# Attention keys padded to 128 rows, and joins finished bank by bank

## The edit

The keys of the two branches are written into a new tile `kz`, one copy for each group, with the 64 rows of the other group set to zero; the score matmul then reads all 128 rows of queries and keys. The zeros are written by GpSimd once for each layer, and each key column block is copied by two ScalarE instructions of 64 rows where there was one of 128. The last two units of a join are both waited for first, and then each bank is completed by itself, with a signal of its own; VectorE waits for each bank.

```diff
--- before.py
+++ after.py
@@ -447,7 +447,7 @@
     wab = M.get(1024, (8, 128))
 
     w1, w2 = M.get(4096, (32, 128)), M.get(256, (2, 128))
-    nqT, kv = M.get(1024, (4, 256)), M.get(1024, (4, 256))
+    nqT, kv, kz = M.get(1024, (4, 256)), M.get(512, (2, 256)), M.get(1024, (2, 2, 256))
     vtok = M.get(560, (2, 280))
     lcb = M.get(4 * 259, (4, 259))
     gl, xc = M.get(1024, (4, 256)), M.get(1024, (4, 256))
@@ -815,21 +815,18 @@
 
         def out_last(b, c_of, ks, sig):
 
-            pair = {}
-            for a in range(2):
-                for k in ks:
-                    if k not in pair:
-                        pair[k] = next_unit()
-                    j, hi, lo = pair[k]
-                    for n in range(2):
-                        e = slice(512 * n, 512 * n + 512)
+            held = [next_unit() for _ in ks]
+            for a in range(2):
+                for n in range(2):
+                    e = slice(512 * n, 512 * n + 512)
+                    for k, (j, hi, lo) in zip(ks, held):
                         ch, cl = c_of(k)
                         ins = mm3(bank(b + 2 * a + n), [(ch[:, quarter(a)], cl[:, quarter(a)], hi[:, e], lo[:, e])],
                                   False, k == ks[1], True)
-                    if a:
-                        ins.then_inc(*W.pe.up(j))
-                    elif k == ks[1]:
-                        ins.then_inc(*X.pe.up(("half", sig)))
+                        if (a, n) == (1, 1):
+                            ins.then_inc(*W.pe.up(j))
+                    if (a, n) != (1, 1):
+                        ins.then_inc(*X.pe.up(("half", sig, a, n)))
 
         def rows_of(src):
             return lambda k: (src[:, 0, k, :], src[:, 1, k, :])
@@ -1341,11 +1338,12 @@
             b = 2 + st % 3
             claim(b)
             pe.wait_ge(att_in[l], 48)
+            pe.wait_ge(*zeroed[l, "kz"])
             mm(bank(b), [(ident_r, al[a][:, h0:h0 + nh, :])], True, False, True)
             o = bank(b).rearrange("p (h s) -> p h s", h=nh)
             for i in range(nh):
-                pr, m = head(h0 + i)
-                ins = mm(o[:, i, :], [(nqT[pr, m, quarter(a)], kv[pr, 1 + br, 0:w_])], False, i == nh - 1, True)
+                hh = h0 + i
+                ins = mm(o[:, i, :], [(nqT[:, hh % 4, quarter(a)], kz[:, hh // 4, br, 0:w_])], False, i == nh - 1, True)
             ins.then_inc(*S.pe.up(("z", l, st)))
             drained[b] = S.act["e", l, st]
 
@@ -1904,8 +1902,13 @@
                 elif c < 12:
                     f(nqT[:, c - 8, :], src, AF.Identity, bias=qb8[:, 4 * l + c - 8:4 * l + c - 7],
                       scale=0.125).then_inc(*X.act.up(("col", l, j)))
+                elif c in (12, 15):
+                    f(kv[:, c // 15, :], src, AF.Identity, bias=bias).then_inc(*X.act.up(("col", l, j)))
                 else:
-                    f(kv[:, c - 12, :], src, AF.Identity, bias=bias).then_inc(*X.act.up(("col", l, j)))
+                    for g in range(2):
+                        r = slice(64 * g, 64 * g + 64)
+                        f(kz[r, g, c - 13, :], src[r], AF.Identity,
+                          bias=bias[r]).then_inc(*X.act.up(("col", l, j) if g else None))
 
         def mix_rows(l, i):
             split()
@@ -2588,8 +2591,8 @@
 
             ahead.step()
             for a in range(2):
-                dve.wait_ge(*(done() if a else X.pe["half", name]))
                 for n in range(2):
+                    dve.wait_ge(*(done() if (a, n) == (1, 1) else X.pe["half", name, a, n]))
                     e = slice(512 * n, 512 * n + 512)
                     i = 2 * a + n
                     b = {"hyb out": 0, "ffn out": 4, "ret out": 0}[name if isinstance(name, str) else name[0]] + i
@@ -2925,8 +2928,8 @@
             if tag[0] == "l1":
                 dve.wait_ge(*S.dve[("on", tag[1]), "rstd"])
             for a in range(2):
-                dve.wait_ge(*(done() if a else X.pe["half", tag]))
                 for i in range(2):
+                    dve.wait_ge(*(done() if (a, i) == (1, 1) else X.pe["half", tag, a, i]))
                     v = src[:, a, 512 * i:512 * i + 512]
                     if tag[0] == "l1":
                         stt(v, bank(2 + 2 * a + i), rn[:, 2 + a:3 + a], v, ALU.mult,
@@ -3258,11 +3261,14 @@
             pool.memset(cscm, 0.0).then_inc(*zeroed.up((l, "pad")))
             pool.memset(kcT, 0.0).then_inc(*zeroed.up((l, "kc")))
             pool.memset(hvm, 0.0).then_inc(*zeroed.up((l, "hv")))
+            for g in range(2):
+                pool.wait_ge(*zeroed.now)
+                pool.memset(kz[64 - 64 * g:128 - 64 * g, g], 0.0).then_inc(*zeroed.up((l, "kz") if g else None))
             load(wab, dr["lru_w"][l].rearrange("m p n -> p m n"), lru_in[l])
 
             pool.wait_ge(*X.act["col", l, 1])
             pool.wait_ge(*zeroed[l, "hv"])
-            for i, (src, pos) in enumerate(((0, "posk"), (3, "posv"))):
+            for i, (src, pos) in enumerate(((0, "posk"), (1, "posv"))):
                 for g in range(2):
                     r = slice(64 * g, 64 * g + 64)
                     k4 = kv[r, src, :].rearrange("p (c l) -> p l c", l=16)
```

## The computation

```python
s = jnp.einsum('bqgrd,bkgd->bgrqk', q_blk, k_w).astype(jnp.float32)
s = s - slopes[:, :, None, None] * dist_w.astype(jnp.float32)
...
for l in range(DEPTH):
    ...
    mix = jnp.concatenate([_rms_norm(y_lru, gn_lru_g[l]), _rms_norm(y_nsa, gn_nsa_g[l])], axis=-1) @ w_out[l]
    x = _layer_norm(ALPHA * x + mix, ln1_g[l], ln1_b[l])
    x = _layer_norm(ALPHA * x + _peer(x, peer_wq[l], peer_subkeys[l], peer_u[l], peer_v[l]), ln2_g[l], ln2_b[l])
```

## Where the time went without the edit

| | |
|---|---|
| median of 3 runs | 2851.88 us (2850.66 to 2853.05) |
| the profiled execution | 2847.72 us, its span 2845.9 us |
| granted clock, mean | 0.992 |
| TensorE busy | 2758.4 us (97%) |
| VectorE busy | 2207.0 us (78%) |
| ScalarE busy | 1601.2 us (56%) |
| GpSimd busy | 86.7 us (3%) |
| share of the chain that ended last | TensorE 84%, VectorE 11%, ScalarE 3% |

### One profiled run, no edit

The page is one execution under the profiler, slowest core; times in us unless marked ns, Lnnn a source line. Parts: engine busy times, 40 slices in busy tenths (PEclk is TensorE's granted clock), DMA queues, the critical chain, the costliest instruction groups (busy, mean ns, idle before and its releaser), DMA issues.

```text
span 2845.9 us, 45138 instructions
## 1 busy us (share of the span) xinstructions
PE 2758.4 (97%) x16972; PEld 2425.3 (85%) x16972; DVE 2207.0 (78%) x3851; ACT 1601.2 (56%) x2771; POOL 86.7 (3%) x150
## 2 busy tenths in 40 slices
PE   8988999999999999999999999999999999999998
PEld 5776887977888879999998888887899999988886
DVE  4766888886655568999887888865789988788787
ACT  3433554344554644678895554545457789755553
POOL 1000111000002000000000000020000000000000
PEclk9999999999999999999999999999999999999999
DMA  8433776764556235666668777752466666687775
GB/s 297 151 113 132 270 266 252 239 236 156 190 186 225 94 120 182 213 212 203 199 196 265 242 242 240 234 196 71 142 197 219 206 204 194 214 262 242 241 242 164
DMA packets 211288, 579.69 MB, mean 204 GB/s; under 512 B 24096, under 2 KB 87872, under 8 KB 210048
## 3 DMA queue, kind: packets, MB, share of 16 engines
q1 hardware_dynamic: 161568, 491.00, 53.3%
q0 software_dynamic: 13792, 53.28, 5.6%
q10 hardware_dynamic: 35712, 32.52, 3.3%
HBM read 541.05 MB, written 35.65 MB: 203 GB/s over the span
## 4 chain that ended last, share of the span: by engine, by line
PE 84%; DVE 11%; ACT 3%; issue 1%; DMA 1%; ACTq 0%; DVEq 0%; POOLq 0%
PE psum L758 83%; DVE gmem L2160 3%; DVE wr L2160 2%; ACT gmem L1549 1%; DVE gmem L2163 1%; DVE xmem L2163 1%; ACT crf L1549 1%; DVE xr L2160 1%; PE psum L839 0%; DMA raw<-in_hyb_qkv 0%; DVE oh_r L2163 0%; ACT wr L1549 0%; DVE xmem L2160 0%; DVE small L2939 0%; DVE gmem L3053 0%
## 5 line engine op out<-in xcount | busy, mean ns | idle before, releaser
L2160 DVE TENSOR_TENSOR wr<-raw,wr 128x1024 fp32r<-128x1024 f32 (+1 forms) x814 | 995.0, 1224 | 407.3 <-ACT wr L1549 402.2
L758 PE MATMUL psum<-xr,wr 128*128 128x256 f32 (+1 forms) x9760 | 1290.6, 292 | 17.3 <-DVE xr L2160 9.1
L758 PEld LDWEIGHTS psum<-xr,wr 128*128 128x128 f32 x9760 | 1234.4, 192 | 62.7 <-DVE xr L2160 14.5
L1549 ACT ACTIVATE wr<-raw 128x1024 fp32r<-128x1024 f32 x808 | 848.0, 1050 | 274.3 <-PE psum L758 247.9
L758 PE MATMUL psum<-wr,cr 128*128 128x512 f32 x3072 | 697.4, 389 | 5.0 <-DVE cr L2160 5.0
L758 PEld LDWEIGHTS psum<-wr,cr 128*128 128x128 f32 x3072 | 576.5, 188 | 125.5 <-ACT cr L1549 3.3
L1549 ACT ACTIVATE cr<-xmem 128x256 fp32r<-128x256 f32 x256 | 107.2, 419 | 338.9 <-PE psum L758 336.8
L1549 ACT ACTIVATE gmem<-psum 128x512 f32<-128x512 f32 (+2 forms) x303 | 169.0, 570 | 208.2 <-PE psum L758 182.7
L758 PE MATMUL psum<-wr,xr 128*128 128x512 f32 (+1 forms) x960 | 234.7, 398 | 4.8 <-DVE xr L2160 1.7
L758 PEld LDWEIGHTS psum<-wr,xr 128*128 128x128 f32 x960 | 175.2, 192 | 48.0 <-issue 6.0
L2163 DVE SCALAR_TENSOR_TENSOR oh_r<-cst,keep,keep_r 128x256 fp32r<-128x256 f32 x512 | 213.0, 477 | 0.0
(11 more groups left out here) (173 smaller groups left out, 1526.2 us busy)
## 6 DMA issues: line engine op xcount, KB each, us to landing
raw<-in_uv SPq DMA_DIRECT2D x512, 512.0 KB, 4.8
raw<-in_ffn_in SPq DMA_DIRECT2D x88, 512.0 KB, 3.6
gs<-xmem ACTq DMA_DIRECT2D x248, 128.0 KB, 3.7
xmem<-gs SPq DMA_DIRECT2D x248, 128.0 KB, 4.4
gmem<-in_ada_w POOLq DMA_DIRECT2D x56, 512.0 KB, 5.0
raw<-in_ffn_out SPq DMA_DIRECT2D x44, 512.0 KB, 3.8
raw<-in_ada_w SPq DMA_DIRECT2D x40, 512.0 KB, 4.1
raw<-in_ret_a SPq DMA_DIRECT2D x32, 512.0 KB, 4.4
```

Of the source, the lines that this page charges most:

```text
L758: ins = pe.matmul(o, a, b, start=first and i == 0, stop=final and i == len(pairs) - 1, skip_group_check=skip)
L1549: return act.activation(o, a, func, **k)
L2160: return dve.tensor_tensor(o, a, b, op)
```

## A guess before measuring

TensorE was taken to set the pace almost everywhere (97% busy). Terms -5 - 2.6 - 2.4 + 0.5 = -9.5 us from 2851.9, some of it kept by fillers, gave 2843.5 us, range 2837.5 to 2849.5.

## Measured

The edit hardly moved the run time (-0.45%).

The kernel took 2838.84 us (2838.13 to 2840.85, 5 runs) against 2851.88 us (2850.66 to 2853.05): 13.0 us faster, ratio 0.9955 with a 95% interval of 0.9941 to 0.9970, so 0.3 to 0.6% faster. The profiled execution took 2840.85 us, the slowest of the five.

A forecast was written before the change was run, and what follows sets the result against it.

The forecast's parts named there:

- the attention: Attention scores in both layers: TensorE loses about 10 us of work, half counted because ScalarE and VectorE share the chain: -5 us.
- the joins: Layer-norm and residual joins: VectorE starts two banks late; taking banks earlier gives -2.6 us and -2.4 us.
- copies and fills: Two more half-height ScalarE copies per layer and two GpSimd fills, said to lie off the path: +0.5 us.
- fillers: Whole kernel: fillers will keep some of the summed 9.5 us gain, leaving 2843.5 us.
- The stage of scores: Attention: a 256-key stage falls from 1.46 to about 0.96 us as padding removes the 128-row to 64-row change.
- What of it reaches the end: Attention: half of about 10 us saved TensorE work counts, as ScalarE's exponentials and VectorE are also on the chain: -5 us.
- the four residual joins: VectorE's eight operations start earlier, limited at the first join by a weight split: 0.6 us each, -2.4 us.
- the four before a layer norm: Layer-norm joins: first bank comes 1.5 us earlier, two of four bank additions hide behind matmuls: about 0.65 us each, -2.6 us.
- The way to slower: Eight joins: claiming both last weight units early makes TensorE wait up to 1.5 us each; about 2859 us, slower chance 0.04.

## Review

### Why the prediction was right

It forecast 2843.5 us, with 2837.5 to 2849.5, and 2838.84 us was measured: 8.4 us of gain forecast, 13.0 us measured. The direction and the main part, the attention, were right. The attention was put too low by 4.2 us, as one route was missing, and the joins too high by 2.7 us. These two errors offset each other by luck. The rest of the 4.6 us between forecast and measurement are 0.5 us put down for copies and fills, 1.1 us allowed for fillers, and 1.5 us by which the two parts measured alone fall short of the whole. The measured time lies 1.3 us above the lower bound of the range. "Half-clock time" below is the time in which TensorE ran at 1.2 in place of 2.4 GHz, worked out from the mean granted clock of all timed runs of a kernel.

- The stage of scores. The prediction said that a stage with 256 keys would go from 1.46 to about 0.96 us when 64-row work no longer alternates with 128-row work. The trace after has 1.00 us. The two terms of that 0.96, 0.25 us for the alibi matmul and 0.73 us for four scores, add to 0.98; they measured 0.32 and 0.68. It is the change of rows that costs: with the alibi matmul of each stage cut into one per head, so that a stage with 256 keys had one more pair of changes, that stage took 1.86 us, 0.40 us more, and the whole kernel, with 40 pairs more, was 19.8 us slower. The same edit with padded keys left the stage at 1.00 us, and the kernel was 12.1 us faster than before. The weight loads show it as well: with padded keys the first score's weights were loaded 0.23 us ahead of their matmul, under the alibi matmul; with 64-row keys the load started only with it, after 0.24 us in which nothing was loaded, and 0.33 us at the change back. The Trainium skill, page "TensorEngine Tiling (Array Packing)", section "Key Properties", says that switching the tiling mode drains TensorE. The trace agrees, if the change between 128 and 64 rows is taken as such a switch: the load behind a change did not run under the matmul before it, and a pair of changes cost 0.40 us.
- What of it reaches the end. The prediction let half of the saved stream count, 5 us, as the chain there also runs through ScalarE and VectorE. That was about right for the stream: in the attention of layer 0 the stages save 5.1 us, and TensorE's waits for the other two engines grow from 4.1 to 6.5 us, which leaves 2.7 us, and 5.4 us if layer 1 is taken for the same. But with padded keys alone the kernel was 9.2 us faster. The failed step is that it knew of no other route than the stream; the granted clock stood at nothing in its sum. In one window of 40 us in each attention the kernel before ran at a clock of 0.91 and 0.87, the one after at 0.96, and over all runs padding took the half-clock time from 51.9 to 40.9 us. Measured on the same work at both levels, a head's alibi and score took 1.66 us at half and 0.92 us at full clock, 45% lost, so these 11 us are worth at most some 5 us, and the 9.2 less 5.4 us leave 3.8 us for them. That the clock can carry a gain was shown by giving each stage its old length back with a dummy matmul of 128 rows: still 11.4 us faster than before (ratio 0.9948 to 0.9976), with the half-clock time down from 56.5 to 33.0 us.
- The joins. The prediction gave 2.4 us for the four residual joins and 2.6 us for the four before a layer norm, 5.0 together. With the joins done bank by bank and 64-row keys the kernel was 2.3 us faster (ratio 0.9991, 0.9982 to 1.0001, which takes in no difference). In their trace the residual joins gave 0.5 us each (0.6 said), bound as said by the weight split ahead of the first addition, and the two joins behind the mixture of experts 0.68 us each (0.65 said). The failed term is the two joins behind the mixer, which close the attention part of each layer: 0.65 us each was forecast, and up to the end of the statistics they lost 0.7 us each, as TensorE waited 1.34 us for the split of the second unit.
- The way to slower. The prediction named the early wait for both last weight units as the strongest danger, up to 1.5 us at each of eight joins. It came at two of the eight: behind the mixer, where the last weight splits end just as TensorE needs them, it idled 1.34 us. When the second unit was waited for only at its first matmul the idle time was 0.56 us, and the statistics came 0.76 and 0.72 us earlier, though only 0.07 us earlier than in the kernel before. At the other six TensorE waited no longer than in the kernel before: the splits had run ahead.
- The added copies and fills. Taken as 0.5 us. With padded keys alone VectorE's operations from 200 us to the first scores at 950 us keep their distance to those of the kernel before within 0.25 us, but for two weight splits near 926 us that come 1.1 us later and have caught up by 934 us. So the two ScalarE copies and two GpSimd fills per layer cost the path nothing that shows.

The main cause of the 13.0 us is thus the padding: 9.2 us by itself, because TensorE no longer changes between 64-row and 128-row work in 24 score stages, which shortens the stream (some 5 us of it reach the end) and keeps its clock up (some 4 us). The joins give some 2 to 3 us.

What stays open: the share of stream and clock in the 9.2 us is a sum and no edit held the clock fixed; whether the clock goes with the changes themselves or with the short times without a matmul at them; and why single half-clock stretches come and go. In the profiled executions the start also differed: after the first 200 us the kernel after was 4.6 us behind the kernel before, in work that the change does not touch, with a granted clock of 0.97 there against 1.00. So the two spans are only 6.9 us apart where the medians are 13.0 us apart.

### What to carry to other kernels

Where short matmuls of 64 rows stand between matmuls of 128 rows, look at the distance from the one before to the one behind, not at their own durations: here 0.4 us per stage lay in the changes, and zero rows that make the score matmuls 128 rows high cost TensorE nothing that shows (four padded scores took 0.68 us, 0.17 each). Then look at TensorE's waits: 2.4 of the 5.1 us saved per layer came back as waiting for ScalarE and VectorE. Read the granted clock of the stretch beside it, and price both: the stream that gets shorter and the half-clock time that goes. When a join is signalled in finer steps, wait for each weight unit at its first use, or TensorE pays ahead of the join for what VectorE gains behind it (0.7 us at two joins here).

### What the runs showed of the hardware

- A pair of changes between 128-row and 64-row matmuls cost 0.40 us at full clock (1.46 to 1.86 us for a stage with one more pair). At each change in the stage shown the next weight load did not run under the matmul before it; without changes it started 0.23 us ahead of its own matmul.
- More such changes in the score stages went with more time at half clock, and fewer with less, even when the stream kept its length: 73 us with 64 pairs, 52 us with 24 pairs, 41 us with none, and 33 us with none and the length filled up (against 56.5 us of the kernel before beside it).
- Half clock cost less than half of the time: a head with 64-row keys took 1.66 us against 0.92 us at full clock, 45% of it lost.
- An alibi matmul of 512 columns cut into two of 256 with a second weight load took no more time: both stages 1.00 us.
